# Small weights and the key mask of the middle stage are loaded in the first stage, into space taken from the unused DMA scratch of GpSimd

## The diff under test

The four loads move from the start of `stage_mix` to `stage_project`, behind the load of panel `P_V` (number 7). Their tiles (12 KB for each partition) are allocated for both stages, and the DMA scratch that the program reserves for GpSimd is set to 1,024 bytes. The key mask gets a row of its own beside `wukt`, where it used the not yet needed `prob`. `w_landed` becomes `small_landed`. Nothing else changes.

```diff
--- before.py
+++ after.py
@@ -271,6 +271,11 @@
                 for n in ADA_BEFORE.get(p, ()):
                     ada_load(sp, n)
                 load_panel(sp, m, p)
+                if p == P_V:
+                    sp.dma_start(m.wuq[:, :, :], io.w_uq.rearrange("(k p) n -> p k n", p=P)).then_inc(m.small_landed, 16)
+                    sp.dma_start(m.wukt, io.w_ukt).then_inc(m.small_landed, 16)
+                    sp.dma_start(m.wuv[:, :, :], io.w_uv).then_inc(m.small_landed, 16)
+                    sp.dma_start(m.kmask, io.kmask).then_inc(m.small_landed, 16)
 
         @block.gpsimd
         def _(pool):
@@ -731,8 +736,7 @@
     with ExitStack() as ctx:
         alloc = lambda name, shape, dt=F32: ctx.enter_context(nc.sbuf_tensor(name, shape, dt))
         sem = lambda name: nc.alloc_semaphore(name)
-        wuq = alloc("wuq", [P, QR // P, AH * AQK])
-        wukt, wuv = alloc("wukt", [NOPE, AH, P]), alloc("wuv", [P, AH, AV])
+        wuq, wukt, wuv = m.wuq, m.wukt, m.wuv
         ckvt, ckvt_lo, cqt = alloc("ckvt", [P, S], F32R), alloc("ckvt_lo", [P, S], F32R), alloc("cqt", [P, QR // P, P])
 
 
@@ -757,7 +761,6 @@
         den, ri, ss, var, sc = (alloc(n, [P, MH]) for n in ("den", "ri", "ss", "var", "sc"))
         num = alloc("num", [P, MH, VA])
 
-        w_landed = sem("w_landed")
         ckvt_split, krt_split, qr_split, qabs_split, mask_ready = (sem(n) for n in ("ckvt_split", "krt_split", "qr_split", "qabs_split", "mask_ready"))
         suf_done, a_ready, rows_done, r_ready, rb_done = sem("suf_done"), sem("a_ready"), sem("rows_done"), sem("r_ready"), sem("rb_done")
         ckvt_done, ckvt_ready, krt_done, krt_ready, cqt_done, cqt_ready = (sem(n) for n in ("ckvt_done", "ckvt_ready", "krt_done", "krt_ready", "cqt_done", "cqt_ready"))
@@ -772,10 +775,6 @@
 
         @block.sync
         def _(sp):
-            sp.dma_start(wuq[:, :, :], io.w_uq.rearrange("(k p) n -> p k n", p=P)).then_inc(w_landed, 16)
-            sp.dma_start(wukt[:, :, :], io.w_ukt).then_inc(w_landed, 16)
-            sp.dma_start(wuv[:, :, :], io.w_uv).then_inc(w_landed, 16)
-            sp.dma_start(prob[ONE:ONE + 1, 0, :], io.kmask).then_inc(w_landed, 16)
             for n in range(P_BM + RAW, P_BM + RAW + XRAW):
                 if n == P_BM + RAW:
                     sp.wait_ge(num_done, 1)
@@ -903,8 +902,8 @@
             dve.sem_inc(a_ready, 1)
             dve.wait_ge(krt_ready, 2)
             dve.tensor_tensor(krt[KL:KL + ROPE, :], m.ps[0:ROPE, 3 * BANK:5 * BANK], krt[KH:KH + ROPE, :], ALU.subtract).then_inc(krt_split, 1)
-            dve.wait_ge(w_landed, 64)
-            dve.tensor_copy(krt[ONE:ONE + 1, :], prob[ONE:ONE + 1, 0, :]).then_inc(mask_ready, 1)
+            dve.wait_ge(m.small_landed, 64)
+            dve.tensor_copy(krt[ONE:ONE + 1, :], m.kmask).then_inc(mask_ready, 1)
             split_lo(dve, m, P_BM)
             split_lo(dve, m, P_BM + 1)
             dve.wait_ge(rows_done, 1)
@@ -1007,7 +1006,7 @@
 
             scores_t(0)
             scores_t(1)
-            pe.wait_ge(w_landed, 64)
+            pe.wait_ge(m.small_landed, 64)
             pe.wait_ge(ckvt_split, 2)
             pe.wait_ge(cqt_ready, 1)
             for half in range(2):
@@ -1427,6 +1426,9 @@
             m.cs, m.ig, m.lf = tmp("cs", [P, 2, NC * ROPE // 2]), tmp("ig", [P, NC, MH]), tmp("lf", [P, NC, MH])
             m.tailsum, m.qlat = tmp("tailsum", [P, OWN, MH]), tmp("qlat", [P, QR])
             m.sq, m.rows = tmp("sq", [P, 2, QR]), tmp("rows", [P, NROWS])
+            m.wuq, m.wuv, up = tmp("wuq", [P, QR // P, AH * AQK]), tmp("wuv", [P, AH, AV]), tmp("wukt", [P, AH * P])
+            m.wukt, m.kmask = kn(up[0:NOPE, :], AH), up[3 * ROPE:3 * ROPE + 1, :]
+            m.small_landed = nc.alloc_semaphore("small_landed")
             stage_project(nc, m, io)
             m.xraw = ctx.enter_context(nc.sbuf_tensor("xraw", [P, XRAW, PW], F32, side="right"))
             stage_mix(nc, m, io)
@@ -1493,7 +1495,7 @@
         const, kmask = core_constants(core)
         maps.append({**shared, "x": np.ascontiguousarray(x), "positions": np.ascontiguousarray(pos.reshape(NC, P).T),
                      "const": const, "kmask": kmask})
-    nc = _bacc.Bacc("TRN2", target_bir_lowering=False, num_devices=CORES)
+    nc = _bacc.Bacc("TRN2", target_bir_lowering=False, num_devices=CORES, dynamic_dma_scratch_size=1024)
     args = {name: nc.dram_tensor(f"in_{name}", v.shape, mybir.dt.from_np(v.dtype), kind="ExternalInput").ap() for name, v in maps[0].items()}
     out = nc.dram_tensor("out_rows", (P, D), F32, kind="ExternalOutput").ap()
     build(nc, args, out)
```

## The computation

```python
cq = rmsnorm(q_lat, g_q_lat[l])
qa = (cq @ w_uq[l]).reshape(B, S, A_HEADS, A_QK)
q_nope, q_rope = qa[..., :A_NOPE], apply_rope(qa[..., A_NOPE:], cos_q, sin_q)
ckv = rmsnorm(kv_lat, g_kv_lat[l])
kva = (ckv @ w_ukv[l]).reshape(B, S, A_HEADS, A_NOPE + A_V)
k_nope, va = kva[..., :A_NOPE], kva[..., A_NOPE:]
k_rope = apply_rope(kr_raw, cos, sin)
oa = mla_attention(q_nope, q_rope, k_nope, k_rope, va).reshape(B, S, A_WIDTH)
```

## Baseline

| | |
|---|---|
| time, median of 3 runs | 430.46 us (429.61 to 430.77) |
| span of the profiled execution, slowest core | 424.5 us (cores 418.1 to 424.5) |
| TensorE busy | 363.6 us (86%) |
| VectorE busy | 304.6 us (72%) |
| ScalarE busy | 249.9 us (59%) |
| GpSimd busy | 35.7 us (8%) |
| moved by DMA | 95.64 MB, 225 GB/s in the mean |

### Its profile

One profiled execution on the slowest core, in us unless ns is written; L12 is line 12 of the kernel. 1 busy time (PEld: TensorE's weight loads), 2 busy tenths in 40 slices (PEclk: granted clock), 3 DMA queues, 4 the chain that ended last, 5 costly groups with the idle time before them and its releaser, 6 DMA issues. The chain is left out here.

```text
span 424.5 us, 5200 instructions; the slowest of 8 cores (418.1 to 424.5 us)
## 1 busy us (share of the span) xinstructions
PE 363.6 (86%) x1870; PEld 305.5 (72%) x1870; DVE 304.6 (72%) x446; ACT 249.9 (59%) x369; POOL 35.7 (8%) x46
## 2 busy tenths in 40 slices
PE   0474999999999998878688899987958999999993
PEld 0363888899999995556476698875736888887882
DVE  1398869586988999754564433439588999998984
ACT  2666546446634536658585941446265988887771
POOL 0268000000200000000002510000000000000000
PEclk9966999999999999998696999999898999999998
DMA  8987899904599998886300006459654999999941
GB/s 203 333 293 249 251 268 350 321 24 148 176 318 321 326 315 262 254 276 208 98 2 0 0 2 200 198 168 361 234 212 125 281 323 341 336 337 314 339 196 51
DMA packets 26572, 95.64 MB, mean 225 GB/s; under 512 B 2801, under 2 KB 2801, under 8 KB 26546
## 3 DMA queue, kind: packets, MB, share of 16 engines
q1 hardware_dynamic: 26546, 95.31, 69.2%
HBM read 94.77 MB, written 0.52 MB: 224 GB/s over the span
## 5 line engine op out<-in xcount | busy, mean ns | idle before, releaser
L165 ACT ACTIVATE whi<-raw 128x1024 fp32r<-128x1024 f32 (+2 forms) x65 | 66.7, 1038 | 55.0 <-DMA raw<-in_panels 32.1
L172 DVE TENSOR_TENSOR wlo<-raw,whi 128x1024 fp32r<-128x1024 f32 (+2 forms) x65 | 77.3, 1200 | 22.0 <-ACT whi L165 21.6
L172 DVE TENSOR_TENSOR wlo<-xraw,whi 128x1024 fp32r<-128x1024 f32 x54 | 64.8, 1222 | 7.9 <-ACT whi L165 7.2
L187 PE MATMUL ps<-whi,uhi 128*128 128x296 f32 (+3 forms) x176 | 60.8, 345 | 7.2 <-DVE wlo L172 7.2
L165 ACT ACTIVATE whi<-xraw 128x1024 fp32r<-128x1024 f32 x54 | 56.3, 1058 | 15.2 <-PE ps L189 15.0
L188 PE MATMUL ps<-wlo,uhi 128*128 128x296 f32 (+3 forms) x176 | 59.5, 338 | 0.0
L189 PE MATMUL ps<-whi,ulo 128*128 128x296 f32 (+3 forms) x176 | 59.3, 337 | 0.0
L187 PEld LDWEIGHTS ps<-whi,uhi 128*128 128x128 f32 x176 | 33.3, 189 | 14.1 <-DVE wlo L172 10.9
L187 PE MATMUL ps<-uhi,whi 128*128 128x512 f32 (+1 forms) x96 | 35.1, 366 | 7.0 <-DVE ulo L498 7.0
L249 DVE SCALAR_TENSOR_TENSOR ada_raw<-ada_raw,csil 128x1024 f32<-128x1024 f32 x32 | 38.7, 1250 | 2.0 <-DMA ada_raw<-in_w_ada 2.0
L187 PE MATMUL ps<-whi,u2hi 128*128 128x512 f32 x88 | 36.3, 413 | 1.2 <-DVE u2lo L1270 0.7
(11 more groups left out here) (258 smaller groups left out, 684.1 us busy)
## 6 DMA issues: line engine op xcount, KB each, us to landing
raw<-in_panels SPq DMA_DIRECT2D x58, 512.0 KB, 7.4
xraw<-in_panels SPq DMA_DIRECT2D x54, 512.0 KB, 9.7
ada_raw<-in_w_ada SPq DMA_DIRECT2D x16, 1024.0 KB, 8.6
gsig<-in_w_ada SPq DMA_DIRECT2D x8, 1024.0 KB, 9.3
arena<-in_x SPq DMA_DIRECT2D x4, 1024.0 KB, 12.5
raw<-in_panels SPq DMA_DIRECT2D x4, 384.0 KB, 7.3
raw<-in_panels SPq DMA_DIRECT2D x3, 444.0 KB, 12.6
wuq<-in_w_uq SPq DMA_DIRECT2D x1, 768.0 KB
```

What stands on the lines that cost most here:

```text
L165: act.activation(m.whi[:, n % SLOTS, 0:width(n)], raw(m, n), ACT.Copy).then_inc(m.w_hi, 1)
L172: dve.tensor_tensor(m.wlo[:, n % SLOTS, 0:width(n)], raw(m, n), m.whi[:, n % SLOTS, 0:width(n)], ALU.subtract).then_inc(m.w_lo, 1)
L187: pe.matmul(out, lhs[0], rhs[0], start=start, stop=False)
```

## Expected

TensorE was taken to set the pace: 3.6 us of removed wait plus part of up to 2.7 us from the clock, capped at 4.7 us by VectorE's path, gave 4.6 us off; predicted 425.8 us, range 424.0 to 427.6.

## On the chip

Change in run time: -1.2%.

The changed kernel takes 423.87 us in the median of 4 runs (423.42 to 425.12), the kernel before, now with 4 runs, 430.03 us (428.45 to 430.77). The ratio is 0.9882, 95% interval 0.9845 to 0.992: 1.2% faster, 5.1 us of 430.03 (3.4 to 6.7). The two medians by themselves are 6.2 us apart; how much of the last microsecond is scatter is not known.

What follows compares the result with a forecast made beforehand.

Steps and rivals of the forecast that it cites:

- a wait of 3.6 us for the key mask is removed: Start of middle stage: TensorE no longer stands 3.62 us for the key mask before the first `wuq` product; 3.6 us off.
- the product starts 4.6 us after the stage's first matmul, with the clock up: Middle stage: first `wuq` product starts at about 203.6 us, not 207.21; if the clock stays up, up to 2.7 us more.
- The sum, 4.6 us off TensorE's stretch: Start of middle stage: removed wait, 3.6 us, plus the counting part of up to 2.7 us from the clock; 4.6 us expected.
- The bound on the sum: Middle stage: ScalarE and VectorE panel splits precede VectorE's gate-row copy, so this path moves by at most 4.7 us.
- the queue of the first stage absorbs 1.28 MB: First stage, behind the panel load at 68.77 us: about 4 us of added queue fits the empty 88 to 92 us.
- The way to 432 us: First stage: later loads arrive 4 us late, a panel or modulation weight holds TensorE longer than the removed wait; slower, chance 0.02.
- everything behind shifts as a whole: Behind the start of the middle stage: the rest of that stage and the tail, chained by TensorE, move together.
- The size on the clock: Whole kernel: measured time predicted at 425.8 us, range 424.0 to 427.6; chance of faster 0.93.

## Looking back

### Why the prediction was right, and which of its terms were off

The main cause of the gain is the removed wait of TensorE at the start of the middle stage, with the slow clock that stood behind it. In the kernel before, TensorE waited 3.1 us in the median (0.3 to 5.7 us, 32 cores of four executions whose loads were in the middle stage) for four small loads before it could multiply the query latent by `wuq`, and the product then took 2.85 to 5.49 us. With the loads in the first stage it never waited (24 cores of three executions) and always took 2.75 us. The way from the stage's first matmul to the product with `wukt` (the product that reads the next of the small weights) fell from 19.7 to 14.9 us, the whole middle stage from 79.0 to 74.1 us in the medians of these cores, by 4.9 us. The measured ratio, 0.9882 (0.9845 to 0.992), is 5.1 us.

- The step "a wait of 3.6 us for the key mask is removed" held. With the loads put back alone the wait was there again (3.3 us median, up to 5.1), and the kernel took 451.07 us against 449.65 of before (457.33 against 452.11 in another set), so no other part of the change is seen to give a gain. With the smaller scratch alone it took 451.49 us against 452.11 and also kept the wait. These times scatter by 6 to 13 us within a set; what carries the argument is the wait itself and the length of the stage on all cores (79.7 and 79.5 us with the loads put back, 78.5 before, 74.7 and 74.0 with the change). Sorted by the core's clock, the spans without the wait also lie 2.3 to 4.4 us below those of before in every band, and with the loads put back in none.
- The step "the product starts 4.6 us after the stage's first matmul, with the clock up" held on 14 of the 24 cores without the wait (there after 4.4 us). On the others, the slowest core of the first profile among them, it started after 6.1 us, and on one after 7.9. On that slowest core the low clock stood ahead of the product instead of in it: 0.76 and 0.67 were granted, and the transposes and scores there took 4.7 us instead of 3.0. What lowers it on some cores only stays open. TensorE had idled 1.66 us between the stages, but on a core with the loads put back it had idled 1.67 us and its scores took the usual 1.95. The Trainium skill, page "TensorE: Matmul & The Clock Gate", section "What's actually happening", has the clock set by how busy TensorE has been of late. The traces of the two slowest cores agree: 0.78 in the gap and 0.50 behind it before, 1.00 in the product after, which has no gap ahead of it. The length of the wait alone does not tell it: behind a wait of 3.07 us on another core the product took 2.85 us, so the clock had stayed up.
- The sum, 4.6 us off TensorE's stretch, came out close (4.80 us between the two slowest cores, 4.8 in the medians of all), but its terms did not on these two cores, and that it met the total there is partly luck. The wait was to give 3.6 us and the clock the remaining 1.0. The product started only 2.13 us sooner after the stage's first matmul, since the low clock had moved ahead of it, and it was 2.66 us shorter, counted in full. Over all cores the first part is larger (8.3 to 4.45 us, 3.9 less) and the second smaller (4.3 to 2.75 us).
- The bound on the sum was right in time but laid on the wrong engine. I had the gain bounded by 4.7 us because VectorE splits two panels before it copies the gate rows. That copy came 14.01 us after the stage's first matmul before and 9.41 on a core with the clock up after, 4.60 less (10.28 on the slowest core, 3.73 less). In the kernel before, though, VectorE was not the last: it had the rotated queries ready at 216.31 us, and TensorE, delayed by its own slow product, took them at 217.23. TensorE's path had 0.9 us more to give. So 4.59 us came off up to there (18.25 to 13.66 us after the first matmul) even with the moved low clock. Where the clock stayed up, TensorE does wait for VectorE, 0.81 us for the rotated queries, and yet the product with `wukt` comes 14.84 us after the first matmul, 5.8 us less than the 20.68 on the slowest core before, more than the bound.
- The step "the queue of the first stage absorbs 1.28 MB" held: it was empty from 88 to 92 us and is now busy there at 399 GB/s, and TensorE is busy all the while. The middle stage starts at 209.2 us with the change and at 209.6 with the loads put back, in the medians of one chip. In the first two profiles it starts 2.0 us later with the change (196.6 and 198.6 us in the medians of the cores), but with the loads put back six cores at a similar clock had 198.2, so the place of the loads is not seen to be the cause; a cost of a microsecond or so is not excluded. The way to 432 us that I had named, a late panel or modulation weight, did not happen.
- The step "everything behind shifts as a whole" held to 0.01 us: from the product with `wukt` to the last stage it is 59.37 us before and 59.36 after on the slowest cores. In the medians of all cores it is 59.2 us with the wait and 58.6 without, so a little more came off there than was forecast; why was not looked into.
- The size on the clock: predicted 4.7 us less (430.46 to 425.8), measured 5.1 us less. The median of 423.87 us, 6.2 us under the 430.03 of before, lies 0.1 us under the range of 424.0 to 427.6; the ratio applied to 430.46 us gives 425.4 us, inside it. Part of the distance lies in the slowest of eight cores: with the wait, the cores needed 16.4 to 22.4 us to reach the product with `wukt`, without it 14.8 to 17.7. This scatter is shown; that it adds to the gain of the slowest core is only argued.

Why the wait was as long as that is told in part by one more run. With the key mask alone, 4 KB, issued at the start of the middle stage and the three weights in the first, TensorE waited on none of the 8 cores: on the one read closely, the mask had landed 4.5 us after its issue at the latest. In the kernel before, behind the 1,280 KB of the weights, it took 6.6 us, and both consumers waited for all four. So the bytes ahead of it made at least 2.1 of the 3.62 us of wait there; up to 1.5 may be its issue 1.6 us after the first of the four. The Trainium skill, page "DMA: Bandwidth & Descriptors", section "Queues, rings and completion order", says that a load's semaphore increment lands only after every earlier write of the same DMA engine. The traces fit that, at most 4.5 against 6.6 us for the same 4 KB.

The space cost nothing that shows. The Trainium skill, page "SBUF — State Buffer", section "SBUF size: 192, 224, or 256?", counts 16 KiB of each partition as scratch for DMA descriptors. No run here measures that size. This kernel issues all its DMAs from SyncE, and with the scratch at 1,024 bytes and nothing else it took 451.49 us against 452.11.

### What to carry to other kernels

At the start of a stage, look for small loads that are issued there and consumed within a few microseconds; issue them into a gap of the queue in an earlier stage, even if space has to be found. A semaphore of its own for each load, so that a product waits only for the weight it reads, needs no space; it was not tried here. Price such a wait with the slow records behind it: here the wait was 3.1 us in the median, and removing it gave 4.9. Set a measured time beside the span of the same execution only, and compare the stage on all cores when the clock of other stages scatters.

### What the hardware showed that was not expected

- A low clock at the start of a stage can stay when the wait behind it is gone. In the seven traces the product with `wuq` could have started after 4.4 to 4.6 us on 36 of 56 cores but only after 6.1 to 6.4 us on 19, and after 7.9 us on one, by the clock of the transposes and scores ahead of it. On that one the granted clock was 0.50 from the stage's start on for 5.2 us. Cores with the wait had it too, 10 of 32, and without the wait 10 of 24.
- The slow records did not follow the wait's length closely: on single cores 2.18 us of wait had 4.53 us of product behind it, 3.07 us had 2.85 us, and 5.71 us had 5.00 us. In the wait of 2.18 us the granted clock was still 1.00, and it fell only in the product behind it (0.63).
- The same kernel before took 430.03, 452.11 and 449.65 us in three sets of runs. On one core of the run with the scratch alone the last stage took 159.4 us, on another 145.6 us, while the stretch from the numerators to the last stage took 29.44 us on both.
